# The modulation sums of each half pass of the gated network in its first three quarters

**Profiler page.** The page is one execution under the profiler, slowest core; times in us unless marked ns, Lnnn a source line. Parts: engine busy times, 40 slices in busy tenths (PEclk is TensorE's granted clock), DMA queues, the critical chain, the costliest instruction groups (busy, mean ns, idle before and its releaser), DMA issues.

```text
span 4069.2 us, 86831 instructions
## 1 busy us (share of the span) xinstructions
PE 3844.8 (94%) x36296; PEld 3265.2 (80%) x36296; DVE 2497.9 (61%) x4413; ACT 1731.1 (43%) x3152; POOL 273.0 (7%) x437
## 2 busy tenths in 40 slices
PE   6999999789988999999999999999999999899999
PEld 3788888566666799989999999977778678787879
DVE  2544587555565677687788787764452553646365
ACT  2544333334433445446444444452342442534354
POOL 0000011222222100000000000000000000000000
PEclk8999999889999999999999999999999999999999
DMA  9422566455555587565666666532223232433335
GB/s 366 146 78 66 196 226 208 130 163 174 176 178 168 187 275 232 195 223 169 219 221 214 221 210 218 184 130 87 69 68 93 63 124 94 130 117 95 116 97 187
DMA packets 289442, 662.45 MB, mean 163 GB/s; under 512 B 21088, under 2 KB 31328, under 8 KB 287536
## 3 DMA queue, kind: packets, MB, share of 16 engines
q1 hardware_dynamic: 233392, 441.74, 33.7%
q0 software_dynamic: 55680, 215.34, 16.8%
HBM read 639.17 MB, written 17.83 MB: 161 GB/s over the span
## 4 chain that ended last, share of the span: by engine, by line
PE 81%; DVE 9%; ACT 4%; issue 3%; DMA 2%; SPq 0%; POOL 0%; DVEq 0%; ACTq 0%; POOLq 0%
PE psum L861 63%; PE psum L826 2%; PE psum L1123 2%; DVE wlo L2207 1%; PE psum L886 1%; PE psum L1173 1%; ACT whi L1572 1%; PE psum L841 1%; DMA ada_head<-in_w_ada 1%; PE psum L1473 1%; DVE smx L2964 1%; PE psum L1188 1%; PE psum L964 1%; PE psum L948 1%; PE psum L949 1%
## 5 line engine op out<-in xcount | busy, mean ns | idle before, releaser
L2207 DVE TENSOR_TENSOR wlo<-raw,whi 128x512 fp32r<-128x512 f32 (+3 forms) x1568 | 1049.4, 681 | 995.4 <-ACT whi L1572 985.2
L1572 ACT ACTIVATE whi<-raw 128x512 fp32r<-128x512 f32 (+3 forms) x1568 | 969.7, 623 | 1470.6 <-PE psum L861 1445.1
L861 PE MATMUL psum<-hhi,whi 128*128 128x512 f32 (+1 forms) x2416 | 831.6, 344 | 37.9 <-DVE hlo L2247 17.4
L861 PE MATMUL psum<-hhi,wlo 128*128 128x512 f32 (+1 forms) x2416 | 812.3, 336 | 0.0
L861 PE MATMUL psum<-hlo,whi 128*128 128x512 f32 (+1 forms) x2416 | 812.0, 336 | 0.0
L861 PEld LDWEIGHTS psum<-hhi,whi 128*128 128x128 f32 x2416 | 461.9, 191 | 133.5 <-issue 55.2
L861 PEld LDWEIGHTS psum<-hhi,wlo 128*128 128x128 f32 x2416 | 461.7, 191 | 47.3
L861 PEld LDWEIGHTS psum<-hlo,whi 128*128 128x128 f32 x2416 | 462.4, 191 | 46.3 <-issue 2.2
L861 PE MATMUL psum<-fhi,whi 128*128 128x256 f32 x1408 | 400.5, 284 | 19.8 <-DVE wlo L2207 15.3
L861 PE MATMUL psum<-flo,whi 128*128 128x256 f32 x1408 | 399.4, 284 | 0.0
L861 PE MATMUL psum<-fhi,wlo 128*128 128x256 f32 x1408 | 399.3, 284 | 0.0
(11 more groups left out here) (433 smaller groups left out, 7043.3 us busy)
## 6 DMA issues: line engine op xcount, KB each, us to landing
raw<-in_w_in SPq DMA_DIRECT2D x328, 512.0 KB, 3.9
ada_raw<-in_w_ada POOLq DMA_DIRECT2D x192, 512.0 KB, 4.5
red_raw<-in_w_adaT POOLq DMA_DIRECT2D x128, 512.0 KB, 4.7
raw<-in_w_out SPq DMA_DIRECT2D x96, 512.0 KB, 3.7
raw<-in_w_gate SPq DMA_DIRECT2D x88, 512.0 KB, 4.6
raw<-in_w_val SPq DMA_DIRECT2D x88, 512.0 KB, 4.3
raw<-in_w_down SPq DMA_DIRECT2D x88, 512.0 KB, 4.4
ada_head<-in_w_ada SPq DMA_DIRECT2D x64, 512.0 KB, 10.1
```

The source lines that it names most:

```text
L861: mm = pe.matmul(dst, l, r, start=(k == 0 and i == 0 and first), stop=(k == nch - 1 and i == 2), skip_group_check=True)
L1572: act.activation(whi[:, lc % HL, 0:width], raw[:, (lc // 2) % RAW, lc % 2, 0:width], ACT.Copy).then_inc(w_hi, 1)
L2207: dve.tensor_tensor(wlo[:, lc % HL, 0:width], raw[:, (lc // 2) % RAW, lc % 2, 0:width], whi[:, lc % HL, 0:width].bitcast(F32), ALU.subtrac ...
```

**Old kernel.**

| | before |
|---|---|
| time, median of 3 | 4070.77 us (4065.65 to 4073.46) |
| profiled execution, its own time | 4070.89 us |
| its span in the trace | 4069.2 us |
| TensorE busy, whole span | 3844.8 us, 94% |
| VectorE busy, whole span | 2497.9 us, 61% |
| 1890 to 2605 us (the gated network): TensorE, VectorE busy | 696.95, 569.87 us of 715 |
| the same stretch: granted TensorE clock, DMA share | 1.00, 0.67 |
| matmul starts in this stretch (2299.75, 2299.87, 2299.99, ...) | 0.12 us apart |

**Task.**

```python
def conv_ffn(h, P):      # D_MODEL 2048, D_FF 5632, 256 tokens
    u = depthwise_conv(h @ P['ffn_w_gate'], P['ffn_conv_w'], P['ffn_conv_b'])
    return (jax.nn.gelu(u, approximate=True) * (h @ P['ffn_w_val'])) @ P['ffn_w_down']

def adaln_params(cond, w_ada, b_ada):
    mod = jax.nn.silu(cond) @ w_ada + b_ada
    shift, scale, gate = jnp.split(mod, 3, axis=-1)
    return shift[:, None, :], scale[:, None, :], gate[:, None, :]
```

**Change tried.**

`lo_ffn` divides the `n` sums of a half pass over three quarters instead of four. With n = 5 the quarters held 1, 1, 1, 2 and now hold 1, 2, 2, 0; with n = 6 they held 1, 2, 1, 2 and now hold 2, 2, 2, 0. The number of sums and the order among them stay.

```diff
 def lo_ffn(c, lc0, n):
     for i in range(4):
         lo(c, range(lc0 + 4 * i + LA, lc0 + 4 * i + 4 + LA))
-        for _ in range((i + 1) * n // 4 - i * n // 4):
+        for _ in range((i + 1) * n // 3 - i * n // 3 if i < 3 else 0):
             reduced(lo_reduced.n, cond_l, junk_l)
             lo_reduced.n += 1
```

**Forecast.** TensorE was taken to bound the kernel where the change acts. Nine stalls (12.9 us) plus 2.4 us at the tenth gave 15.3 us, less 1 us for late refills: 4056 us forecast, between 4049 and 4065.

**Effect.** Change in run time: -0.43%.

The changed kernel takes 4054.78 us (median of 5, 4047.97 to 4055.94), the kernel before 4071.49 us beside it (median of 5). The ratio is 0.9957, with an interval of 0.9943 to 0.9972: 0.3 to 0.6% faster. The span in the trace went from 4069.2 to 4053.7 us.

The account below looks back on a forecast made before the run.

Parts of the forecast that it names:

- The main cause: End of the up half pass: two VectorE sums, 2314.24 to 2316.66, delay the gate product, its split and the next low half.
- the evenness of the load: Follow-up rival: evenness of load or refills over all half passes counts; about half the gain, 4063 us, from either half pass alone.
- the number of sums in the last quarter: Follow-up rival: too much VectorE work in the up half pass's last quarter, wherever placed; loss stays, 71.0 us a pass, 4071 us.
- The nine stalls: Ends of nine passes: TensorE's 1.43 us idle for the next low half disappears, 12.9 us in all.
- The tenth wait: Before the last down pass: the 5.2 us wait for the product's split shrinks by the whole 2.4 us.
- The lead of TensorE: End of a pass: next low half ready near 2317.6 us, before TensorE asks for it at 2318.6 us.
- The margin behind a pair of sums: Quarters with two sums: VectorE finishes the next low half about 1.1 to 1.4 us before it is needed.
- The sums ahead of the convolution: Two sums there gate nothing TensorE waits for, so moving them counts for nothing.
- Late transfers: Buffer refills, about 5.8 us where a pair straddles two buffers, longest landing 15.9 us: 1 us taken off the gain.
- The way to a slower kernel: Transfers late in most of twenty half passes, TensorE losing over 1 us each: about 20 us lost, 4076 us; slower 0.03.

**Why the prediction was right.**

**The main cause.** Two modulation sums of 1.21 us each stood on VectorE right ahead of the gate product at the end of every pass. They held up the product, its split and the next low half by 2.42 us. TensorE had three chunks in hand, ran out of them at the end of nine passes, and waited 2.4 us longer than it had to at the end of the tenth. Moving those sums earlier in the up half pass took the pass from 71.00 to 69.31 us and the ten passes from 710.71 to 693.10 us, 17.6 us less. With the sums of the up half pass moved alone, the ten passes took 693.15 us, against 693.10 us with the whole change and 710.71 us before; with those of the gate half pass moved alone they took 710.74 us and the kernel did not change (ratio 1.0, 0.9988 to 1.0013). With the same two sums left in the last quarter, but behind its first low half, the passes took 693.43 us. It is their place, and neither the evenness of the load nor the number of sums in the last quarter, that counts.

**The nine stalls: right in kind, too small in size.** The prediction summed the profile's waits, nine of 1.43 us, to 12.9 us. The second to the tenth pass, which each begin with one of the nine, became 1.69 us shorter each, 15.2 us. This is the term that was mis-sized, by 2.3 us. The bracket counts idle time from the end of the matmul before, which the trace puts 0.28 us behind its start, though matmuls follow each other every 0.12 us. These are the matmuls of the kernel before around one such wait:

```profile
2318.35 0.28 PE L861 MATMUL psum<-fhi,wlo 128*128 128x256 f32 x1
2320.06 0.38 PE L861 MATMUL psum<-fhi,whi 128*128 128x256 f32 x1 [1.43 <-DVE wlo L2207]
2320.28 0.28 PE L861 MATMUL psum<-flo,whi 128*128 128x256 f32 x1
2320.40 0.28 PE L861 MATMUL psum<-fhi,wlo 128*128 128x256 f32 x1
```

From start to start it is 1.71 us, of which 0.12 is normal: 1.59 us lost. The first start behind the pause, 0.22 us on, loses 0.10 more. That is 1.69 us. The Trainium skill, "Perfetto Trace Analysis", section "Tensor Engine Instruction (MATMUL, LD_WEIGHTS)", says that the profiler does not observe the end of a TensorE instruction but estimates it from the instruction's size and a delay of the on-chip memory. By that, starts are the safer measure, and this trace agrees, since the sum over starts (1.69 us) gives the change of the pass and the bracket (1.43 us) does not.

**The tenth wait: right.** The whole 2.4 us was to come off the wait for the split that ends the network; it fell from 5.2 to 2.7 us (5.15 to 2.74 in the rows of the matmuls behind it). The last split comes earlier by this 2.42 us as well. Together, 9 times 1.69 plus 2.42 gives 17.6 us, and the passes became 17.61 us shorter.

**The lead of TensorE: right, a little too large.** VectorE's next low half was to be ready 1.0 us before it is asked for. The asking time, 2318.6 us, was the modelled end of the matmul before the wait (2318.35 plus 0.28), but the next one was due at 2318.47 us. Two sums of together 2.42 us had cost 1.59 us from start to start, so the lead was 0.83 us. With one sum left ahead of the product TensorE lost 0.39 us from start to start, so the lead was 1.21 less 0.39, or 0.82 us. It was enough: after the change no low half comes late.

**The margin behind a pair of sums: right.** With two sums in a quarter, VectorE was to finish the next low half 1.1 to 1.4 us before it is needed. In the changed kernel the low half behind the pair of the third quarter runs from 2307.82 to 2308.51 us, and TensorE starts on its chunk at 2309.63 us, 1.1 us later.

**The sums ahead of the convolution: right.** They were to count for nothing. Moved alone, they changed no wait of TensorE in the network: nine of 12.9 us together and one of 5.2 us, as before.

**Late transfers: a deduction for nothing.** The prediction took 1 us off for refills that come late, with a longest landing of 15.9 us in view. That maximum came from another part of the kernel. In the network the longest was 7.0 us before and 6.9 us after, and no sum waited for its tile. The way to a slower kernel, 1 us lost in each of twenty half passes, did not occur in any of the five kernels that moved sums: the longest landing in the network lay between 6.3 and 7.5 us, and no sum waited for its tile.

**The total.** 4056 us was forecast and 4054.78 us measured. The closeness is partly luck. The mechanism gave 17.6 us where 15.3 less 1 had been forecast, and the medians differ by 16.7 us. The interval of the ratio allows 11 to 23 us, so the medians agree with 17.6 us but can't tell it from 14.3 us; the splits in the traces can. The profiled executions differ by 15.5 us, because code that the change leaves alone took other times. Six traces, all with the same instructions ahead of the network, have the first split between 1890.18 and 1896.63 us. What causes those 6.4 us is open. The part behind the last split took 1467.23 us before and 1463.97 us after. The first 192 matmuls behind the wait took 25.39 and 24.77 us of that, for a reason of the clock that is told below. What follows them took 1437.7 to 1440.6 us in the six traces: 1440.4 in the kernel before, 1437.7 in the changed one, but also 1440.6 us with the two sums early in the last quarter, where the passes are as short as with the change. So these 2.6 us are not a gain of the change as far as the traces show; their cause is open too.

**What to carry to other kernels.**

Filler work on an engine that runs ahead of TensorE is free only where that engine can catch up before something that can't be done early. Put it early in a stretch of regular chunks, never right ahead of the dependent step (here product, split, next low half), and compare the delay with the lead: the part within the lead is free (0.82 us here), the rest costs its full length in every pass (1.20 us for the second sum). To price a stall of TensorE from a profile, take the distance of the matmul starts less the normal one and add the slow first start; the idle figure was 15% too small here (1.43 against 1.69 us), and for the short stalls with one sum left it was less than half (0.23 against 0.49 us).

**What the runs showed of the hardware.**

In the traces of both kernels TensorE's clock was low behind the wait that ends the network, though the wait was halved. Granted clock and work right behind it, before and after (window; then PE, PEld, DVE, ACT, POOL busy with instruction counts; granted clock, DMA share, GB/s):

```profile
2603.00:2607.00 4.00, 3.53 (x16) 3.54 (x17) 1.01 (x3) 0.55 (x2) 1.72 (x2) 0.50 0.45 109
```

```profile
2591.00:2595.00 4.00, 3.79 (x22) 3.79 (x23) 1.45 (x3) 0.63 (x1) 1.72 (x2) 0.68 0.49 136
```

After 5.15 us of idle time the matmuls ran at 1.2 GHz from the first on, 0.21 us apart, until 2608.1 us. After 2.74 us of idle time they started at 2.4 GHz, fell to 1.2 GHz at 2592.5 us, 1.3 us after the restart, and came back at 2595.7 us. The first 192 matmuls behind the wait took 25.39 us before and 24.77 us after on the chain of waits.

The length of the wait alone doesn't settle what the clock does. With the sums of the up half pass moved alone, the wait was 2.74 us as well, and the clock did not fall at all: the same 192 matmuls took 23.30 us. This is the same stretch in that trace:

```profile
2585.00:2589.00 4.00, 4.00 (x35) 4.00 (x35) 1.40 (x3) 1.26 (x2) 1.71 (x2) 1.00 0.61 158
```

| sums in the kernel | wait, us | clock behind it | 192 matmuls, us |
|---|---|---|---|
| as before | 5.15 | 1.2 GHz from the first matmul on | 25.39 |
| gate half pass moved | 5.15 | 1.2 GHz from the first matmul on | 24.87 |
| one left ahead of the product | 3.94 | 1.2 GHz from the first matmul on | 25.87 |
| two early in the last quarter | 3.01 | 2.4 GHz, then 1.2 GHz 0.9 us after the restart | 24.80 |
| all moved (the change) | 2.74 | 2.4 GHz, then 1.2 GHz 1.3 us after the restart | 24.77 |
| up half pass moved | 2.74 | 2.4 GHz throughout | 23.30 |

Each row is one execution. Two executions with the same wait differ by 1.5 us, so a difference of this size between two traces isn't to be put down to the change. The nine waits of 1.43 us in the passes did not lower the clock: it is 1.00 over the passes before as well as after.

The Trainium skill, "TensorE: Matmul & The Clock Gate", section "Wait — 56ns, not 53.3ns?", gives the distance of back-to-back matmuls as the columns over the clock, with about 2.5 ns more at 2.4 GHz. For 256 columns that makes an estimated 213 ns at 1.2 GHz and an estimated 109 ns at 2.4 GHz. The traces agree with the first (0.21 us) and show 0.12 us in place of the second, and the measured 0.12 us is what counts here. Each matmul of these rows also has a weight load of its own; what makes the difference no run shows.
